# Weaving the first block's mixers with its dense units on one Trainium2 core

## The edit

The work of the mixers is dealt out anew; sums and their precision stay, but for the order in which `mix_out` adds its tiles.

1. The last four units of `mix_in` (`late_units`, from `LATE` = 16) are no longer run ahead of the inverses. They are woven with the inverses of chunks 0 and 1, one product after each step, two a round. The head norms 1 to 3, the second half of the short convolution and the transposes of v move with them, and the last exponentials of RWKV go one unit earlier.
2. The inverses of chunks 2 and 3 share `rounds` with both halves of attention, 39 rounds in place of 40. They alone keep unread matmuls, three instead of two ahead of a level. The second half starts five rounds late, and its two empty steps stand ahead of its first block as before.
3. `mix_out` is split in two sets of eight units. `mix_a` holds the six tiles of attention and convolution, `mix_b` the two of RWKV (the weights' rows are put in that order before the launch). Each set adds to `XC` on its own, so there are eight more evictions on DVE. `mix_a` is woven with the state, one product after each of its steps; its last seven stand around the group norm. `mix_b` follows.
4. The state has no unread matmuls any more. PE waits in other places, and the state's update on DVE is one instruction per piece instead of two.
5. In `residual`, in the mixers and in every other place with squares, DVE adds a unit's square after the next unit's eviction, from one of two buffers.

```diff
-            rounds(inverses(l, 0), inverses(l, 1), attention(l, 0), later(2, attention(l, 1)))
-            rounds(prepare(l, 0))
-            for c in range(4):
-                rounds(run_state(l, c), *([prepare(l, c + 1)] if c < 3 else []))
-            group_norm(l)
-            for u in ids["mix_out", l][SLOTS:]:
-                unit(u, H1H, H1L)
+            late = late_units(l)
+            rounds(later(2, inverse(l, 0, False)), late, later(2, inverse(l, 1, False)), late)
+            pe.wait_ge(ACT.sem, ACT.at("rms_rs", l, 3))
+            rms(l, 4)
+            rounds(inverse(l, 2, True), inverse(l, 3, True), attention(l, 0), later(5, attention(l, 1)))
...
+            output = output_a(l)
+            rounds(state(l), output)
+            group_norm(l, output)
+            for n, u in enumerate(ids["mix_b", l]):
+                unit(u, H1H, H1L, (lambda g, k: ("lo", ("rwkv", l), k)) if n == 0 else None)
...
         for n in range(KD):
-            plan(("mix_out", l), wmix_out[l][:, :, n * P:(n + 1) * P], KD, X_FIRST, DVE)
+            plan(("mix_a", l), wmix_out[l][:, 0:6, n * P:(n + 1) * P], 6, X_FIRST, DVE, bank=6 + n % 2)
+        for n in range(KD):
+            plan(("mix_b", l), wmix_out[l][:, 6:8, n * P:(n + 1) * P], 2, X_FIRST, DVE, bank=4 + n % 4, k0=6)
...
+        def inverse(l, c, pause):
...
+            if c == 0:
+                pe.wait_ge(ACT.sem, ACT.at("rms_rs", l, 0))
+            if c >= 2:
+                pe.wait_ge(ACT.sem, ACT.at("evict", ids["mix_in", l][-1]))
+                pe.wait_ge(ACT.sem, ACT.at("rms_rs", l, 4))
...
-                if lv > 1:
-                    keep_busy(b1, 2)
+                if pause and lv > 1:
+                    keep_busy(b1, 3)
...
             for n, u in enumerate(us):
-                begin(u, n < split)
...
-                if squares:
-                    add_square(tag, 0, n)
+                if squares and n:
+                    add_square_1(tag, n - 1)
                 finish(u)
+            if squares:
+                add_square_1(tag, KD - 1)
```

More of the change, by code:

```diff
@@ L700, in run_state, with output_a @@
-            m.then_inc(PE.sem, PE.tick("rw_y", l, c))
-            yield
-            yield
-        def group_norm(l):
-            us = ids["mix_out", l][0:SLOTS]
+                yield
+                within(l, c + 1, 1)
+                yield
+                yield
+                within(l, c + 1, 2)
+                yield
+        def output_a(l):
+            for u in ids["mix_a", l]:
+                ready_unit(u)
+                for k in range(units[u].kt):
+                    products(u, [k], H1H, H1L, k == 0, k == units[u].kt - 1)
+                    yield
@@ L723, in group_norm @@
-            for u in us:
-                products(u, [4, 5], H1H, H1L, False, True, lambda g, k: ("lo", ("rwkv", l), k - 4))
+            for _ in range(4):
+                next(beside, None)
+            for i in range(2):
+                pe.wait_ge(ACT.sem, ACT.at("gn_sq", l, i))
+                pe.matmul(bank[2 + i][:], blk, tmpf[:, 2 * i, :], start=True, stop=True).then_inc(
+                    PE.sem, PE.tick("gn_var", l, i))
+            rounds(beside)
         def mix(l):
@@ L1188, in group_norm @@
             act.wait_ge(DVE.sem, DVE.at("gn_y", l, i))
[L1189 removed]
+            act.copy(H1H[:, 6 + i, :], lw[:, i, :]).then_inc(ACT.sem, ACT.tick("hi", ("rwkv", l), i))
             yield
[L1192 to L1194 removed]
         def mix(l):
@@ L1615, in gate_gain, with evict, residual @@
                 DVE.sem, DVE.tick())
-        def residual(us, tag, squares, split=0):
+        def evict(u, n):
+            xa = XC[:, n, TC:TT]
+            v.wait_ge(PE.sem, PE.at("unit", u))
+            v.wait_ge(DVE.sem, DVE.n)
+            v.scalar_tensor_tensor(xa, bank[units[u].bank][:], small[:, 8 + n:9 + n], xa, ALU.mult, ALU.add).then_inc(
+                DVE.sem, DVE.tick("evict", u))
+        def residual(us, tag, squares):
             if squares:
@@ L1952, in mix @@
             rounds(norm(("mix", l), 0, H1H, H1L, TC, 0, T, NORM_1, {-1: us[2], 0: us[3]}))
[L1953 removed]
+            for n, u in enumerate(ids["mix_in", l][0:LATE]):
                 begin(u)
                 beside_projection(l, n)
[L1956 to L1964 removed]
+            late = late_units(l)
+            rounds(later(2, inverse(l, 0, False)), late, later(2, inverse(l, 1, False)), late)
+            rounds(inverse(l, 2, True), inverse(l, 3, True), attention(l, 0), later(5, attention(l, 1)))
+            output = output_a(l)
+            rounds(state(l), output)
+            rounds(group_norm(l, 0), group_norm(l, 1), output)
+            residual(ids["mix_b", l], ("ffn", l, 1), True)
         def post_norm(tag, j, t0, nt, ks, between=lambda k: None):
```

572 lines of the change are left out of this document (328 added, 244 removed).

## The computation

```python
h = h + 0.5 * (1.0 + gt1) * swiglu(hn, w_ffn1_in[l], w_ffn1_out[l])
hn = rms_norm(h, g_mix[l]) * (1.0 + sc2) + sh2
proj = hn @ w_mix_in[l]                                  # 1024 -> 2560
p_att, p_rwkv, p_conv = jnp.split(proj, ..., axis=-1)
y_att = sliding_window_sink_attention(p_att, ...)        # 512 wide
y_rwkv = rwkv7_time_mix(p_rwkv, ...)                     # 256 wide
y_conv = short_conv_mix(p_conv, conv_w[l])               # 256 wide
mixed = jnp.concatenate([y_att, y_rwkv, y_conv], axis=-1) @ w_mix_out[l]
h = h + (1.0 + gt2) * mixed
```

## The kernel as it stood

| | us |
|---|---|
| median of three runs | 4232.32 (4229.09 to 4234.43) |
| the profiled execution | 4212.57 |
| its span in the trace | 4211.3 |
| PE busy in the span | 3767.0 (89%) |
| DVE busy | 2337.1 (55%) |
| ACT busy | 1453.7 (35%) |
| mixers of layer 0, from unit 16 of `mix_in` to the sum of squares behind `mix_out` | 534.6 to 808.8 |
| the same of layer 1 | 1661.5 to 1937.9 |

### Its profile

The page is one execution under the profiler, slowest core; times in us unless marked ns, Lnnn a source line. Parts: engine busy times, 40 slices in busy tenths (PEclk is TensorE's granted clock), DMA queues, the critical chain, the costliest instruction groups (busy, mean ns, idle before and its releaser), DMA issues.

```text
span 4211.3 us, 45751 instructions
## 1 busy us (share of the span) xinstructions
PE 3767.0 (89%) x18548; PEld 3087.7 (73%) x18548; DVE 2337.1 (55%) x3907; ACT 1453.7 (35%) x2261; POOL 85.9 (2%) x124
## 2 busy tenths in 40 slices
PE   5999988899999999888999996679999969667998
PEld 3888677688878877776887783467888858455886
DVE  5566564488665655636785574445323366445344
ACT  3322452422242235423223424534212252444222
POOL 0000000000000000000000000000000000000000
PEclk8999999899999999989999997889999989888999
DMA  6665210266646633004553120011222212002332
GB/s 223 196 196 157 80 36 1 81 202 192 190 143 195 195 110 100 6 1 150 178 187 105 51 60 31 1 40 51 66 61 66 64 44 78 36 21 65 95 97 84
DMA packets 570833, 414.16 MB, mean 98 GB/s; under 512 B 10848, under 2 KB 535392, under 8 KB 569856
## 3 DMA queue, kind: packets, MB, share of 16 engines
q1 hardware_dynamic: 531680, 269.52, 21.9%
q0 software_dynamic: 32640, 125.84, 8.9%
q10 hardware_dynamic: 6304, 15.89, 1.0%
HBM read 407.95 MB, written 2.10 MB: 97 GB/s over the span
## 4 chain that ended last, share of the span: by engine, by line
PE 83%; DVE 8%; ACT 6%; DMA 2%; issue 1%; ACTq 0%; DVEq 0%
PE bank L450 24%; PE bank L451 24%; PE bank L452 24%; PE bank L889 2%; PE bank L620 1%; PE bank L862 1%; PE bank L804 1%; ACT L959 1%; PE bank L611 1%; ACT L961 1%; DVE OUT L1974 1%; DVE XC L1976 1%; DVE ada_dump L1548 1%; PE bank L536 1%; DVE WL L1530 0%
## 5 line engine op out<-in xcount | busy, mean ns | idle before, releaser
L450 PE MATMUL bank<-H1H,WH 128*128 128x512 f32 x1856 | 742.5, 400 | 80.5 <-DVE H1L L1599 43.7
L1530 DVE TENSOR_TENSOR WL<-stage,WH 128x1024 fp32r<-128x1024 f32 (+1 forms) x518 | 623.4, 1204 | 258.0 <-ACT WH L952 256.9
L451 PE MATMUL bank<-H1L,WH 128*128 128x512 f32 x1856 | 730.5, 394 | 0.0
L452 PE MATMUL bank<-H1H,WL 128*128 128x512 f32 x1856 | 729.9, 393 | 0.0
L952 ACT CAST WH<-stage 128x1024 fp32r<-128x1024 f32 (+1 forms) x518 | 534.8, 1033 | 554.0 <-DMA stage<-in_w_mlp 250.6
L450 PE MATMUL bank<-HH,WH 128*128 128x512 f32 (+1 forms) x1584 | 565.4, 357 | 43.3 <-DVE HL L1599 27.5
L451 PE MATMUL bank<-HL,WH 128*128 128x512 f32 (+1 forms) x1584 | 561.1, 354 | 0.0
L452 PE MATMUL bank<-HH,WL 128*128 128x512 f32 (+1 forms) x1584 | 559.8, 353 | 0.0
L451 PE MATMUL bank<-GL,WH 128*128 128x512 f32 (+1 forms) x1472 | 545.9, 371 | 0.0
L450 PE MATMUL bank<-GH,WH 128*128 128x512 f32 (+1 forms) x1472 | 545.7, 371 | 0.0
L452 PE MATMUL bank<-GH,WL 128*128 128x512 f32 (+1 forms) x1472 | 545.5, 371 | 0.0
(11 more groups left out here) (371 smaller groups left out, 3797.9 us busy)
## 6 DMA issues: line engine op xcount, KB each, us to landing
ada_w<-in_w_ada POOLq DMA_DIRECT2D x120, 1024.0 KB, 5.5
stage<-in_w_ffn_in SPq DMA_DIRECT2D x176, 512.0 KB, 3.9
stage<-in_w_mlp SPq DMA_DIRECT2D x128, 512.0 KB, 3.7
stage<-in_w_ffn_out SPq DMA_DIRECT2D x64, 512.0 KB, 3.9
stage<-in_w_in SPq DMA_DIRECT2D x46, 512.0 KB, 3.6
stage<-in_w_mix_in SPq DMA_DIRECT2D x40, 512.0 KB, 3.7
stage<-in_w_ffn_out SPq DMA_DIRECT2D x32, 384.0 KB, 3.2
stage<-in_w_mix_out SPq DMA_DIRECT2D x16, 512.0 KB, 5.4
```

The source lines that it names most:

```text
L450: pe.matmul(out, WH[:, s, k, :], hi[:, k, t0:t0 + nt], start=first and k == ks[0], stop=False)
L451: pe.matmul(out, WH[:, s, k, :], lo[:, k, t0:t0 + nt], start=False, stop=False)
L452: m = pe.matmul(out, WL[:, s, k, :], hi[:, k, t0:t0 + nt], start=False, stop=last and k == ks[-1])
L1530: v.tensor_tensor(WL[:, s, 0:kt], stage[:, s, 0:kt], WH[:, s, 0:kt].bitcast(F32), ALU.subtract).then_inc(DVE.sem, DVE.tick("w_lo", u))
```

## Measured

Change in run time: +0.48%.

The changed kernel takes 4246.25 us (median of 13 runs, 4237.26 to 4250.09) against 4222.65 (13 runs, 4215.54 to 4234.96) for the kernel before on the same chip. The ratio is 1.0048, 95% interval 1.0037 to 1.0059: slower by half a per cent, where a gain of 8 us was forecast. 4246 lies in the range given and is the number worked out for the second rival, but that is luck twice over: it came by another mechanism, and the rival's number was 14 us over a base of 4232, while the median of 13 runs of the kernel before is 10 us lower.

What follows compares the result with a forecast made beforehand. No engine is full in the inverses with attention; chains of small steps end last. 59 + 4 + 57 + 38 + 72 + 42.4 = 272.4 us, layer 1 270, together 8 less: 4232.3 becomes 4224, range 4196 to 4250.

Steps and rivals of the forecast that it cites:

- the second rival: Attention alone makes the kernel slower, chance 0.29; with 46 us there and 60 beside inverses 2 and 3, +14, 4246.
- Part 4: The state with `mix_a`: 72 us a layer, against 60.8 and 68.3 before; bounds 67 and 79.
- Part 2: Inverses 2 and 3 beside attention, 21 rounds: 57 us a layer, between 53 and 62.
- Parts 1, 3 and 5: Unit 16 to end of inverse 1, 59 us; attention alone, 38; group norm to sum of squares, 42.4 and 40.
- Part 3: Attention alone, 18 rounds after the inverses end: 38 us a layer, between 33 and 44, PE working a third of it.
- From there it is slower: If attention alone takes 46 us a layer, the total is +8, and from there the kernel is slower.
- 41 products go in, 27.9 us: In the state: 41 products of `mix_a` were to be woven in, adding 27.9 us of PE work a layer.
- the price 0.68: For products woven into the state: each starts 0.68 us after the one before, at the upper clock.
- The bound above: Upper bound for the state with `mix_a`: 79 us, if changes between 64 and 128 rows cost more beside a product.
- the block's chain of 12.5 us: In attention, a block's scores, masks, largest, Exp, copy and further small steps take 12.5 us, the last part by estimate.
- The fourth rival: The weave does nothing: PE waits between unit 16 and inverse 1's end and in the state; chance 0.09, 4230.
- old front: The front is unit 16 to the end of attention; forecast 158 us a layer, against 152 and 149 before.

Runs made afterwards that it cites:

- `e1_seven_held`: Changed kernel, but the weave ends with the state: 41 products of `mix_a` in it, seven around the group norm; 4237.95 us, 1.0029 of the kernel before.
- `e3_state_alone`: Changed kernel with no product in the state, all 48 of `mix_a` around the group norm; 4297.06 us, 1.0171 of the kernel before.
- `e4_front_before`: Changed kernel, but unit 16 to the end of attention laid out as in the kernel before; 4217.87 us, 0.9984 of the kernel before.
- the three smaller edits: Changed kernel, each alone: late units ahead of inverses 0 and 1, 4250.27 us; attention's second half two rounds late, 4248.30; inverses 2 and 3 without unread matmuls, 4240.55.
- `e2_nineteen_held`: Changed kernel, but 29 products of `mix_a` woven into the state and 19 around the group norm; 4224.30 us, 1.0008 of the kernel before.
- `e6_front_nineteen`: Changed kernel with unit 16 through attention laid out as before, and 29 `mix_a` products in the state, 19 around the norm; 4202.29 us, 0.9947 of the kernel before.
- `e11_best_no_unread`: As `e6_front_nineteen`, without the two unread matmuls ahead of each level of the four inverses; 4194.38 us, 0.9930 of the kernel before.
- `e7_unread_in_gaps`: Changed kernel, all 48 `mix_a` products around the group norm, three unread matmuls in each of the state's 41 gaps; 4278.88 us, 1.0129 of the kernel before.

## Afterwards

### Why the prediction was wrong

- **The sign.** The sum had 272.4 and 270 us where 288.7 and 283.8 were measured. The step that failed is Part 4, with Part 2 behind it; Parts 1, 3 and 5, 141 to 143 us of the sum a layer, were each right to 2 us. The rival on the slower side was built on Part 3, which came out at 37.6 for 38. "From there it is slower" was right in the total, by another part.
- **Part 4, "41 products go in, 27.9 us".** They took 41.8 and 40.5 us. First, it is 48. The change's item 3 is wrong as told: the last seven do not stand around the group norm, because `rounds` exhausts both chains. They cost 0.70 each, 4.9 us. `e1_seven_held` puts them where the prediction had them. The work of the state falls by 4.5 us in both layers and the kernel by 8 us, about the forecast's gain, but only layer 0's state is shorter for it; layer 1's lost the same time to a lower clock.
- **Part 4, the price 0.68.** The other 41 cost 0.87 each in layer 1, 8 us more than the forecast had for them. The bound above named it ("if each change between 64 and 128 rows costs more when a product is its neighbour"). I took the value near the lower end, though the row it came from the earlier trace rows has products alone on both sides.
- **Part 4, the other terms.** They were too large, and hid part of the miss. Own steps, waits and clock had 38.8, some 3 and 2 us; measured are 36.6 and 38.6 us of steps with the clock's share in them, and 1.0 us of waits. Duration times one minus clock gives 2.4 us lost in layer 1, near the 2 allowed, and 5.7 in layer 0, whose patch behind the wait for `rw_M` was not foreseen.
- **Part 2, 57 against 62.** The half of the 127 us that inverses 2 and 3 had was taken over, and it was 57.9 and 56.3 us. Idle time came out as before. What was not carried over is the clock: 0.94 and 0.92 for 0.97 and 1.00, with the lower level around the end of one wait of nearly 5 us. That the wait set it off is not shown. The bound 62 held it.
- **Part 3** came out at 37.6 for 38, but not by its terms. PE worked for 48% of it where a third was written, at clock 0.74 where "near 0.65" was, and the block's chain of 12.5 us was not measured by itself. Some of the agreement may be luck. The Trainium skill's rule (TensorE: Matmul & The Clock Gate, Part 1, HAM oscillation) would have given 44; the measured 37.6 at 0.74 lies nearer to the row. In the state the trace agrees with the rule, and with shorter waits than those of the page's own example, which outlast its bursts: small steps alone, with no wait over 1.7 us between them, ran at 0.52, and filling the gaps with any work, even unread, brought 0.93 to 0.97.
- **What the weave is for.** The prediction said it "can only fill idle time", and priced it by that. In the empty state idle time is 13 us and the lower clock costs some 30. The kernel before had bought part of this back with eight unread matmuls a chunk (clock 0.85 and 0.73 in the earlier trace rows), so against that kernel the weave had much less to win than against an empty state.
- **The fourth rival,** the weave does nothing, is refuted for an empty state (`e3_state_alone`, +51 us over the changed kernel). Against the kernel before it is nearer the truth: with the old front the woven state, `mix_b` and the squares are worth 0.16% together.
- **The front** lost 11.7 and 14.6 us, of which 6 and 9 were forecast. Taking two inverses away from attention gave back only their own PE time, and in attention alone PE is idle for 19.7 us. This is what the idle times say and what `e4_front_before` gives back as a whole; the three smaller edits found no single part of the front that pays for it.

### What to carry to other kernels

Before pricing a weave, count how many pieces each chain has and what happens when one ends first; then price the piece from a row in which it has its future neighbours. Price matmuls at the clock that they will get, and keep waits apart: duration times clock is the work only where PE has no idle time. Ask also what the old kernel already had in the gaps. A stretch of small dependent steps is worth filling until the clock is up and the waits are gone; further filler costs its full time and belongs where PE still waits. An engine that is "busy" 84% of a stretch can still run it at half speed, so look at the clock's column before the busy one.

### What the runs showed of the hardware

- A state of small matmuls with no filler: PE busy 67.2 of 80.2 us and a granted clock of 0.52 in both layers, with no single wait over 1.7 us in it.
- Where next to no gap is left, the clock still falls to its lower level, for 3 to 7 us at a time: once in the changed kernel's first state behind its start and not in its second. With the same order of instructions in the state, `e2_nineteen_held` had 0.97 and 63.8 us, `e6_front_nineteen` 0.90 and 68.2, `e11_best_no_unread` 0.95 and 65.2, each the same in both layers to 0.1 us. The last two differ from the first in the front only, and each of the three ran on another chip. What sets it off is open; no run isolated it.
- Between small steps, three unread matmuls of 128 columns cost 0.83 us from start to start (34.2 us for 41 groups in `e7_unread_in_gaps`), as much as a product of three matmuls of 512 columns there (0.84).
